# A two-layer mLSTM and latent-attention step with a mixture of experts: where the router's inputs are made, and how the last expert's rows are combined

**Trace summary.** The page is one execution under the profiler, slowest core; times in us unless marked ns, Lnnn a source line. Parts: engine busy times, 40 slices in busy tenths (PEclk is TensorE's granted clock), DMA queues, the critical chain, the costliest instruction groups (busy, mean ns, idle before and its releaser), DMA issues.

```text
span 1651.5 us, 28321 instructions
## 1 busy us (share of the span) xinstructions
PE 1568.8 (95%) x12300; PEld 802.0 (49%) x12300; DVE 442.1 (27%) x911; ACT 306.4 (19%) x552; POOL 88.2 (5%) x147
## 2 busy tenths in 40 slices
PE   7999899999989999699999999999999999999992
PEld 5557699999856667523333333333333333333330
DVE  2323555545445531521111111111111111111113
ACT  2102344433112320011110111111110101111102
POOL 0301100001131000000000000000000000000001
PEclk9999799999999998789999999999999999999997
DMA  9905444257531056069999999999999999999972
GB/s 348 267 2 82 78 153 157 86 145 205 199 105 59 7 220 257 29 252 393 394 386 397 392 387 395 394 385 393 384 393 394 379 394 389 390 396 389 378 305 95
DMA packets 216975, 448.04 MB, mean 271 GB/s; under 512 B 11029, under 2 KB 45530, under 8 KB 216858
## 3 DMA queue, kind: packets, MB, share of 16 engines
q1 hardware_dynamic: 207488, 425.81, 70.9%
q0 software_dynamic: 7984, 19.91, 4.8%
q10 hardware_dynamic: 1386, 0.57, 0.1%
HBM read 436.03 MB, written 10.22 MB: 270 GB/s over the span
## 4 chain that ended last, share of the span: by engine, by line
PE 91%; DVE 3%; DMA 2%; issue 1%; SPq 1%; ACT 1%; POOL 0%; ACTq 0%; POOLq 0%; DVEq 0%
PE bank L962 35%; PE bank L965 12%; PE bank L438 8%; PE wide L965 6%; PE bank L442 4%; PE bank L444 4%; PE bank L443 4%; PE bank L916 2%; PE bank L646 2%; PE wide L992 2%; PE bank L797 1%; PE bank L492 1%; PE bank L704 1%; PE bank L692 1%; PE bank L815 1%
## 5 line engine op out<-in xcount | busy, mean ns | idle before, releaser
L962 PE MATMUL bank<-mring,arena 128*32 128x512 f32 x4032 | 639.7, 595 | 1.1 <-DVE arena L1537 1.1
L963 PE MATMUL bank<-mring,arena 128*32 128x512 f32 x1344 | 635.0, 595 | 0.0
L962 PEld LDWEIGHTS bank<-mring,arena 128*32 128x32 f32 x4032 | 159.8, 110 | 373.0 <-issue 364.6
L965 PE MATMUL bank<-mring,arena 128*32 128x512 f32 x1792 | 234.1, 594 | 0.0
L1852 ACT ACTIVATE arena<-bank 64x512 f32<-64x512 f32 x56 | 33.3, 594 | 736.5 <-PE bank L965 736.5
L442 PE MATMUL bank<-ffparts,wpart 128*128 128x288 f32 (+1 forms) x528 | 158.3, 300 | 0.3 <-DVE wpart L1039 0.3
L443 PE MATMUL bank<-ffparts,wpart 128*128 128x288 f32 (+1 forms) x528 | 156.0, 295 | 0.0
L444 PE MATMUL bank<-ffparts,wpart 128*128 128x288 f32 (+1 forms) x528 | 155.5, 295 | 0.0
L963 PEld LDWEIGHTS bank<-mring,arena 128*32 128x32 f32 x1344 | 143.3, 110 | 0.0
L1564 DVE TENSOR_TENSOR arena<-arena,bank 64x512 f32<-64x512 f32 x56 | 38.1, 680 | 353.2 <-ACT arena L1854 353.2
L965 PEld LDWEIGHTS bank<-mring,arena 128*32 128x32 f32 x1792 | 58.4, 110 | 134.7 <-issue 134.7
(11 more groups left out here) (392 smaller groups left out, 1395.1 us busy)
## 6 DMA issues: line engine op xcount, KB each, us to landing
mring<-in_w_gate_m SPq DMA_DIRECT2D x112, 1024.0 KB, 13.2
mring<-in_w_up_m SPq DMA_DIRECT2D x112, 1024.0 KB, 14.2
mring<-in_w_down_m SPq DMA_DIRECT2D x112, 1024.0 KB, 13.7
ring<-in_w_in_a SPq DMA_DIRECT2D x6, 2048.0 KB, 19.8
ring<-in_w_down_d SPq DMA_DIRECT2D x8, 1344.0 KB, 6.9
ring<-in_w_gate_d SPq DMA_DIRECT2D x5, 2048.0 KB, 10.8
ring<-in_w_up_d SPq DMA_DIRECT2D x5, 2048.0 KB, 7.9
ring<-in_cache_ckv SPq DMA_DIRECT2D x40, 128.0 KB, 2.1
```

Of the source, the lines that this page charges most:

```text
L962: pe.matmul(oX[strip(q), :], x[:, c, strip(q)], wA[c], start=(first and c == 0), stop=(last and c == 1))
L963: pe.matmul(oX[strip(3), :], x[:, c, strip(2)], wB[c], start=(first and c == 0), stop=(last and c == 1))
L965: ins = pe.matmul(oY[strip(q), :], x[:, q // 2, strip(q % 2)], wB[q // 2], start=first, stop=last)
```

**Old kernel.**

| what | value |
|---|---|
| median of 3 runs | 1652.9 us (1649.85 to 1654.03) |
| the profiled execution's own time | 1653.03 us |
| its span | 1651.5 us |
| mean granted TensorE clock over the span | 0.968 |
| PE busy | 1568.8 us, 95% |
| DVE busy | 442.1 us, 27% |
| ACT busy | 306.4 us, 19% |
| all DMA traffic | 448.04 MB, mean 271 GB/s |
| chain that ended last | PE 91%, DVE 3%, DMA 2%, issue 1%, ACT 1% |

**Task.**

```python
def rms_norm(x, g):
    return x * rsqrt(mean(x * x, axis=-1) + EPS) * g        # EPS = 1e-6

# mla_layer ends with the output product, o (T, 1024), w_o (1024, 1024)
x = x + o @ w_o

def moe_swiglu(x, g_norm, w_router, w_gate, w_up, w_down):
    xn = rms_norm(x, g_norm)
    logits = xn @ w_router                                  # 8 experts
    top_v, top_i = top_k(logits, 2)
    top_w = softmax(top_v)
    gate = sum(one_hot(top_i, 8) * top_w[..., None], axis=-2)
    y = 0
    for e in range(8):
        he = silu(xn @ w_gate[e]) * (xn @ w_up[e])          # (1024, 3584) each
        y = y + gate[..., e:e + 1] * (he @ w_down[e])       # (3584, 1024)
    return y

x = x + moe_swiglu(x, ...)
y = rms_norm(x, g_final)
```

**Modification.** The factor of the norm is no longer applied before the router. VectorE multiplies each finished residual block by the gain alone, and while the following block of the output product is made, TensorE adds that block into the logits and into the sum of squares (rows 64 and 96 of one bank), and turns it to token-major form. Both sums are then turned to token-major form, where the factor is three columns, one for each tile of tokens; ScalarE applies it as it copies the rows out, and VectorE applies it to the difference of the two best logits. The plain rows for the residual are turned after the first list of tokens is made, and ScalarE copies them. The last item is written out apart: its rows are neither stored nor gathered. A table of 96 slots by 288 tokens, weighted by the gates, is made in it, two halves of three products spread its rows over the tokens, and the rows of the seven earlier items are gathered and added while it runs. Some semaphores are shared between uses.

```diff
+        xsg = area(2304, DC, T)
+        sums = area(6144, T)
...
-        expert_out = mring[:, 3:6, :].rearrange("p h n -> p (h n)").rearrange("p (k t n) -> p k t n", k=2, t=3)
+        rows_in = [area(4096, 2, D), area(10624, 2, D), area(4096, 2, D)]
+        lastT = area(12672, T, rows=TCAP)
...
+
+            def router_sums(m):
+                pe.wait_ge(S["xn_ready"], DC // 2 + 3 * DC + m + 1)
+                pe.wait_ge(S["sq_ready"], 2 * DC + CT + QT + m + 1)
+                pe.matmul(bank[7][64:64 + E, 0:T], wg[:, m, 0:E], xsg[:, m, :], start=(m == 0), stop=(m == DC - 1))
+                return pe.matmul(bank[7][96:96 + E, 0:T], ones[:, 0:E], acc_sq[:, m, :], start=(m == 0), stop=(m == DC - 1))
+
+            def turn_tokens(m, tiles):
+                half, q = divmod(m, 4)
+                for t0, tn, tt in tiles:
+                    o = bank[(0, 1, 5, 6, 4, 2)[2 * tt + half]]
+                    ins = pe.transpose(o[0:tn, q * P:(q + 1) * P], xsg[:, m, t0:t0 + tn], ident)
+                return ins
+
             for m in range(DC):
                 name = f"wo{m // 4}"
                 arrived(name)
...
                         pe.wait_ge(S["uv_free"], k + 1)
                     ins = pe.matmul(o[:, 0:T], w[:, k, (m % 4) * P:(m % 4 + 1) * P], xn[:, k, :], start=(k == 0), stop=(k == DC - 1))
                 done_d(ins, name if m % 4 == 3 else None)
-
-
-            sum_squares(5, DC, acc_sq, 2 * DC + CT + QT)
-            pe.wait_ge(S["xn_ready"], DC // 2 + 4 * DC)
-            pe.wait_ge(S["ld_wr"], 16)
+                if m:
+                    router_sums(m - 1)
+                    turn_tokens(m - 1, TOK if m - 1 < 4 else TOK[0:2])
+            router_sums(DC - 1).then_inc(S["lg_full"], 1)
+            turn_tokens(DC - 1, TOK[0:2])
+            pe.wait_ge(S["gd_free"], n_gd[0])
+            for m in range(4, DC):
+                ins = turn_tokens(m, TOK[2:])
+            ins.then_inc(S["gd_full"], 1)
+
+            pe.wait_ge(S["st_copied"], 2)
             for t0, tn, tt in TOK:
-                ins = product(bank[4][0:tn, tt * E:(tt + 1) * E], [(xn[:, k, t0:t0 + tn], wg[:, k, 0:E]) for k in range(DC)])
+                pe.transpose(bank[7][0:tn, tt * E:(tt + 1) * E], sums[64:64 + E, t0:t0 + tn], ident[64:64 + E, 64:64 + E])
+                ins = pe.transpose(bank[3][0:tn, tt * E:(tt + 1) * E], sums[96:96 + E, t0:t0 + tn], ident[96:96 + E, 96:96 + E])
             ins.then_inc(S["lg_full"], 1)
-
-            for src in (xn, xT):
-                for t0, tn, tt in TOK:
-                    for half in range(2):
-                        o = out_d()
-                        for q in range(4):
-                            ins = pe.transpose(o[0:tn, q * P:(q + 1) * P], src[:, half * 4 + q, t0:t0 + tn], ident)
-                        done_d(ins)
-            pe.wait_ge(S["gd_free"], n_gd[0])
...
             pe.wait_ge(S["p_made"], 1)
             slots()
             pe.wait_ge(S["idx_made"], 1)
+            pe.wait_ge(S["gd_free"], GD_MOE + 6)
+            for t0, tn, tt in TOK:
+                for half in range(2):
+                    for q in range(4):
+                        ins = pe.transpose(bank[(0, 3, 5, 6, 4, 2)[2 * tt + half]][0:tn, q * P:(q + 1) * P],
+                                           xT[:, half * 4 + q, t0:t0 + tn], ident)
+                    ins.then_inc(S["gd_full"], 1)
+            pe.wait_ge(S["gd_free"], GD_MOE + 12)
...
-            def item(it):
+            def item(it, last=False):
...
+                    if last and j == 4:
+                        pe.wait_ge(S["lw_ready"], 1)
...
+                    if last and j == 2:
+                        pe.wait_ge(S["lw_made"], 1)
+                        for t0, tn, tt in TOK:
+                            ins = pe.transpose(bank[6][0:TCAP, t0:t0 + tn], Pm[0:tn, tt, 0:TCAP], ident[0:tn, 0:tn])
+                        ins.then_inc(S["lw_full"], 1)
...
-            for it in range(0, E - 1):
+            for it in range(0, E - 2):
                 item(it)
             pe.wait_ge(S["tables_ready"], 1)
-            n_items = pe.value_load(ints[0:1, 0:1], min_val=E, max_val=ITEMS)
-            with pe.Fori(E - 1, n_items) as it:
+            final = pe.value_load(ints[0:1, 6:7], min_val=E - 1, max_val=ITEMS - 1)
+            with pe.Fori(E - 2, final) as it:
                 item(it)
+            item(final, last=True)
+            for half in range(2):
+                pe.wait_ge(S["yl_ready"], half + 1)
+                for t0, tn, tt in TOK:
+                    pe.matmul(bank[(0, 1, 2, 3, 6, 7)[2 * tt + half]][0:tn, :], lastT[:, t0:t0 + tn],
+                              ybuf[0:TCAP, half * CW:(half + 1) * CW], start=True, stop=True).then_inc(S["mix_full"], 1)
...
+            v.wait_ge(S["kv_stored"], 64)
+            v.memset(rt[:, :], 0.0).then_inc(S["rt_clear"], 1)
+            v.wait_ge(S["rt_clear"], 1)
+            v.memset(rstd, 1.0).then_inc(S["rt_clear"], 1)
             for m in range(DC):
                 add_residual(m)
-            normalise(5, DC, xT, "g_ffn_m", xn, "xn_ready")
-
-
-            for dst in (xtk, acc):
-                for t0, tn, tt in TOK:
-                    for half in range(2):
-                        o = in_d()
-                        free_d(v.tensor_copy(dst[0:tn, tt, half * CW:(half + 1) * CW], o[0:tn, :]))
+                v.wait_ge(S["gd_free"], n_gd[0])
+                v.tensor_scalar(xsg[:, m, :], xT[:, m, :], gain("g_ffn_m", m), None, ALU.mult).then_inc(S["xn_ready"], 1)
             v.wait_ge(S["lg_full"], 1)
+            v.tensor_copy(sums[64:64 + E, :], bank[7][64:64 + E, 0:T]).then_inc(S["st_copied"], 1)
...
+                if tt == 0:
+                    v.wait_ge(S["std_ready"], 5)
+                    v.reciprocal(rstd, rstd).then_inc(S["rs_ready"], 1)
...
-            v.tensor_tensor(gk[:, :, 1:2], top[:, :, 1:2], top[:, :, 0:1], ALU.subtract).then_inc(S["mask_ready"], 1)
+            link(v.tensor_tensor(gk[:, :, 1:2], top[:, :, 1:2], top[:, :, 0:1], ALU.subtract))
+            v.wait_ge(S["rs_ready"], 1)
+            v.tensor_tensor(gk[:, :, 1:2], gk[:, :, 1:2], rstd.unsqueeze(2), ALU.mult).then_inc(S["mask_ready"], 1)
...
+            spare = sel.rearrange("p a b -> p (a b)")
+            limit, gl = spare[:, 0:1], spare[:, 1:4]
+            keep, gkeep, glast = (spare[:, a:a + 6].rearrange("p (k t) -> p k t", k=2) for a in (4, 10, 16))
+            link(v.tensor_scalar(limit, nf[:, 0:1], float(TCAP), -float(TCAP), ALU.mult, ALU.add))
+            link(v.tensor_scalar(keep, rowf, limit, None, ALU.is_lt))
+            link(v.tensor_tensor(rowf, rowf, keep, ALU.mult))
+            link(v.tensor_tensor(gkeep, gk.rearrange("p t k -> p k t"), keep, ALU.mult))
+            link(v.tensor_tensor(glast, gk.rearrange("p t k -> p k t"), gkeep, ALU.subtract))
+            link(v.tensor_tensor(gl, glast[:, 0, :], glast[:, 1, :], ALU.add))
             link(v.tensor_scalar(outrow[:, :, :], rowf, 0.0, None, ALU.max))
 
-            def item(it):
+            def add_rows(t0, tn, tt):
+                v.wait_ge(S["gd_free"], GD_MOE + 12)
+                v.wait_ge(out_full[tt], 32)
+                for k in range(2):
+                    v.scalar_tensor_tensor(out=acc[0:tn, tt, :], in0=rows_in[tt][0:tn, k, :], scalar=gkeep[0:tn, k, tt:tt + 1],
+                                           in1=acc[0:tn, tt, :], op0=ALU.mult, op1=ALU.add).then_inc(S["part_added"], 1)
+                    v.wait_ge(S["part_added"], 2 * tt + k + 1)
...
+                if last:
+                    for tt in range(3):
+                        ins = v.tensor_scalar(Pm[:, tt, :], Pm[:, tt, :], gl[:, tt:tt + 1], None, ALU.mult)
+                    ins.then_inc(S["lw_made"], 1)
...
+                    if last and j == 3:
+                        v.wait_ge(S["lw_full"], 1)
+                        v.tensor_copy(lastT, bank[6][0:TCAP, 0:T]).then_inc(S["lw_ready"], 1)
+                    if last and 3 <= j < 6:
+                        add_rows(*TOK[j - 3])
                 turned(CE - 1)
-                take_tokens(it + 2)
+                if last:
+                    v.wait_ge(S["used"], it * IH + IH)
+                    v.wait_ge(S["y_stored"], it * 16 + 16 * (EXTRA + 1))
+                    v.tensor_copy(ybuf[0:TCAP, 0:CW], bank[4][0:TCAP, :]).then_inc(S["yl_ready"], 1)
+                else:
+                    take_tokens(it + 2)
                 v.wait_ge(S["y_hi"], it + 1)
-                v.tensor_tensor(ybuf[0:64, CW:D], ybuf[0:64, CW:D], bank[5][0:64, :], ALU.add).then_inc(S["y_free"], 1)
-
-            for it in range(0, E - 1):
+                v.tensor_tensor(ybuf[0:64, CW:D], ybuf[0:64, CW:D], bank[5][0:64, :],
+                                ALU.add).then_inc(S["yl_ready" if last else "y_free"], 1)
...
-            for t0, tn, tt in TOK:
-                v.wait_ge(out_full[tt], 32)
-                for k in range(2):
```

(178 more changed lines are left out.)

**Forecast.** The chain of waits was taken as almost all TensorE, busy throughout the expert items, which only move over; the change shortens the gaps at both sides. 1652.9 - 12.5 - 16 = 1624.4 us, range 1617 to 1633.

**Outcome.** Change in run time: -2.2%.

The kernel went from a median of 1653.31 us (four runs beside it) to 1616.53 us (1616.07 to 1617.79). The ratio is 0.9777, with a 95% interval of 0.9764 to 0.9791: 36.8 us faster.

What follows compares the result with a forecast made beforehand.

Steps and rivals of the forecast that it cites:

- 12.5 us ahead: Gap between attention's output product and the first expert product: first expert product at 694 to 695 us, a 12.5 us gain.
- 16 us behind: Gap from the last expert product to the last scaling: 10.5 us in place of 27, a gain of 16 us.
- the price of a block's extra work: Between output products: two more products and three turns per block, 1.5 us, or 12 us over eight blocks.
- the last block's residual and the turned sums: After the output products: 2 us allowed for these, with the logits ready near 675 us.
- the way from the choice to the first expert product: Start of the choice of experts to the first expert product: 18.6 us, kept from the kernel before.
- 1 us for the plain rows: Before the tokens are turned: 1 us added because the plain rows must be out of their banks first.
- Behind the experts: After the last expert product: copy, six products, six additions of 0.69 us and the same norm, 10.5 us in all.
- The six products: After the last expert product: six products of about 0.85 us each, in place of store and gather.
- The feared way to a slower end: Last item: gathers land late in the weight stream, VectorE holds up TensorE some 45 us, 1669 us; slower 0.04.

**Why the prediction was wrong.**

**The main cause of the gain.** The change takes serial work out of both ends of the stretch of expert products, and no engine does notably less. Ahead of the experts the gain is 19.0 us (79.6 to 60.5), behind them 15.4 us (29.3 to 14.0). With only the end put back to the old form the kernel took 1631.58 us, 15.05 us more than with the whole change and about 21 less than before, so the gain ahead of the experts does not need the new end. The new end alone was not run.

**The direction and the mechanism held.** The forecast said that TensorE waits at the two sides of the experts, that the change shortens both waits, and that the items only move. In both traces TensorE is busy 100 us of the 100 us from 740 to 840 us. The forecast's gains, 12.5 us ahead and 16 us behind, make 28.5; the measured 36.8 lies past the range.

**The step that failed: the price of a block's extra work.** The forecast priced each block's two products at 0.51 us each, one behind the other, and three turns at 0.16 us, "1.5 us, or 12 us over eight blocks". In the trace after, a block's two sums take 0.58 us together and its three turns 0.48 us: 1.06 us, or 8.5 over eight blocks. The two sums write 8 rows each, at rows 64 and 96, which lie in different groups of 32 output rows, and their products start 0.01 us apart: they run at the same time. When both were written to the same 32 rows (and the second to another bank), the pair took 1.06 us instead of 0.58, and the stretch before the experts grew by 3.6 us. The 3.5 us between 12 and 8.5 are the largest single part of the miss of 8.3. The Trainium skill has a rule that fits, on its page "TensorEngine Tiling (Array Packing)", section "Key Properties": different tiles can execute weight loads and products in parallel. Here the trace agrees, with starts 0.01 us apart. It could have been read from the trace before: inside an item three products of L962 start from 750.51 us on, a fourth (L963), for the last group of 32 rows of the same bank, at 750.53, and the next four 0.43 us later.

**The rest of the miss ahead of the experts.** The forecast had 2 us for the last block's residual and the turned sums on top of the output products and the extra work, and with rounding 47.5 us in all from the first output product to the choice; measured are 43.2. The work of the last two blocks, its waits and the turned sums came to 2.8 us where the forecast had 5, since the sums of the seventh block fill part of the wait for the eighth. Against that, the output products took 34.2 us and not 32.9, at a low clock for longer. The forecast then carried 18.6 us over from the trace before for the way from the choice to the first expert product and added 1 us for the plain rows; measured are 17.3. Of the 2.3 us between, 0.6 are the choice itself (its first clearing of a table of 0.51 us was moved ahead), 0.4 the ranks (3.92 to 3.56 us) and 0.6 the turning of the tokens (1.53 to 0.89 us), both the same work at a higher granted clock (at the turning 0.50 before and 1.00 after), and the plain rows cost 0.3 instead of 1.

**What was luck.** The first output product came 0.7 us earlier, in code that the change leaves alone, and the expert products took 1.3 us less, by their clock. With the ranks' 0.4 and less the 1.3 us that the output products lost, about 1.1 us of the gain is start and clock, which differ between traces of the same code (the first output product came between 624.3 and 632.5 us in six traces). The time lies 0.5 us below the range: that it fell outside at all is within this luck. That the forecast was 6.5 us short ahead of the experts (12.5 against 19.0) is not.

**Behind the experts** the forecast was close: 10.5 us from the last expert product to the last scaling, measured 11.6 (26.9 before). The six products took 0.98 us each and not 0.85.

**What the gain is not.** The change puts the router's sums between the output products, and one would say that it hides them there. With the sums of seven blocks moved behind all the output products, the stretch stayed at 60.3 us against 60.5. TensorE is the limit in both orders, so nothing of its own work is hidden. What left the path is 28.1 us of steps on three engines between the output products and the choice, in place of which stand about 9 us: the sums have only 8 columns, the norm's factor comes as three columns and not as a 128 by 288 reciprocal (1.97 us) and eight normalised blocks (3.54 us), and the rows are copied beside the choice. Only the last of these was tested by itself: with the choice made to wait for the scaled rows, the stretch grew by 3.5 us (the wait itself was 3.6).

**The feared way to a slower end**, gathers that land late beside the weight stream and hold up TensorE through VectorE, did not come. The gathers inside the last item landed in a median of 9.1 us (5.4 before), and TensorE stayed busy 99.35 of 100 us there; the 0.65 us missing came 16 us after the last gathered rows were added.

**What to carry to other kernels.**

Price a product by the output rows it uses, not only by its count: here two products of 8 columns that write different groups of 32 rows took 0.58 us together, and 1.06 us on the same rows. Start times in a trace show where products already run side by side (0.01 to 0.02 us apart here). Busy times that add up to more than their stretch do not: on the same rows, one behind the other, the two products counted 0.65 us each within 1.06, since their lengths are modelled to the end of the pipeline. Moving work beside the chain paid here (3.6 us for the copies of the rows); moving it within the queue of the engine that is the limit did not (60.3 us against 60.5). Look at which steps leave the chain. When a carried-over stretch follows work that changes, ask again what it costs, and compare variants by the stretch that they touch where the rest of the program varies by more than the effect, with the granted clock inside that stretch beside it.

**What the runs showed of the hardware that had not been expected.**

The first expert products began at different clocks in traces of kernels whose code is the same there. The stretches from the first expert product on, with the granted clock in the third column from the right, for the kernel before, for the kernel after, and for the kernel in which both sums write to the same 32 output rows:

```profile
707.10:709.10 2.00, 2.00 (x12) 0.58 (x16) 1.66 (x11) 0.00 (x0) 0.00 (x0) 0.50 0.00 0
709.10:711.10 2.00, 2.00 (x12) 0.38 (x8) 0.51 (x3) 0.00 (x0) 0.00 (x0) 0.50 0.00 0
```

```profile
687.35:689.35 2.00, 2.00 (x12) 0.58 (x16) 1.66 (x11) 0.00 (x0) 0.00 (x0) 0.50 0.00 0
689.35:691.35 2.00, 2.00 (x16) 0.44 (x12) 1.54 (x9) 0.00 (x0) 0.00 (x0) 0.68 0.00 0
```

```profile
689.94:691.94 2.00, 2.00 (x20) 0.68 (x24) 1.66 (x11) 0.00 (x0) 0.00 (x0) 1.00 0.00 0
```

A clock of 0.50 is the lower of the two levels, 1.2 GHz. Where the experts began at it, as before and after the change, their products took 915.1 and 913.8 us in all. In the two traces where they began at 1.00 (2.4 GHz), with the end put back and with both sums on the same rows, they took 912.4 and 912.2; with the old and the new last item alike, so the new one costs nothing that shows. In the other two the mean over the first 2 us was 0.54 and 0.65, and they took 913.9 each. Just ahead of the experts, from the choice to their first product, TensorE was busy 6.63 of 18.61 us before and 10.34 of 17.32 after. So 1.3 us of the gain lie in this stretch and go with its clock: in steps of 2 us from its start, the first step at 1.00 began 6 us on before the change and 4 us on after it. At the products of attention's output it went the other way, 4 us on before and 6 us on after, and there they took 1.3 us longer. Why the kernel with both sums on the same rows, which does the same things in those 17 us as the kernel after, began at the full clock is not settled by these runs.
